# Retention trunk on eight cores: the gate by one Silu on ScalarE, the group norm's reciprocal root by a power on GpSimd

### What is the reference?

```python
q, k, v, g = split(h @ w_in)                 # 4 heads: 256, 256, 512, 512 columns of each
y = retention_forward(q, k, v) + retention_backward(q, k, v)
mu  = mean(y, axis=-1)                       # over the 512 columns of one head
var = mean(square(y - mu), axis=-1)
y = (y - mu) * rsqrt(var + 1e-6)             # per-head group norm
return (silu(g) * y) @ w_out                 # silu(g) = g * sigmoid(g)
```

### What was edited?

The gate is one Silu from the PSUM bank into `SG`; VectorE's product is gone, and what waited for that product (`d_gt`) waits for the Silu (`a_sg`). The reciprocal root of the variance is an addition and a power on GpSimd, two instructions on [128, 2], one after the other. ScalarE's order in a block becomes gate 0, norm 0, norm 1, gate 1. GpSimd's becomes reciprocal root, decayed q, and the two products, where the products stood ahead of the decayed q.

```diff
@@ constants
+        c_eps = view(stz, 928, [2], F32)
+        c_mhalf = view(stz, 936, [2], F32)
...
+            e.memset(c_eps, 1e-6)
+            e.memset(c_mhalf, -0.5).then_inc(g_c, 1)
+            e.wait_ge(g_c, 1)
@@ TensorE: v_tile, qk_unit, gate, mlp_w1 (the last of these four shown)
-                    e.wait_ge(d_gt, 16 * hh + 2 * (b - 1) + i + 1)
+                    e.wait_ge(a_sg, 16 * hh + 2 * (b - 1) + i + 1)
...
@@ ScalarE
-                def sg_first(n, b, i):
+                def gated(n, b, i):
...
                     e.wait_ge(p_g, n + 1)
-                    return mine(e.activation(SG[n % 4], P(i), AF.Exp, scale=-1.0))
...
-                    return mine(e.activation(SG[n % 4], SG[n % 4], AF.Ln, bias=onev))
...
-                    e.activation(SG[n % 4], SG[n % 4], AF.Exp, scale=-1.0).then_inc(a_sg, 1)
...
-                    return mine(e.activation(grs[:, b % 2, :], gmv[:, b % 2, :, 1], AF.Ln, bias=epsv))
...
-                    e.activation(grs[:, b % 2, :], grs[:, b % 2, :], AF.Exp, scale=-0.5).then_inc(a_gr, 1)
+                    e.activation(SG[n % 4], P(i), AF.Silu).then_inc(a_sg, 1)
...
                 for b in range(9):
                     n = 16 * hh + 2 * b
                     if b < 8:
-                        m0 = sg_first(n, b, 0)
...
+                        gated(n, b, 0)
                     if b > 0:
                         normalised(b - 1, 0)
...
                         normalised(b - 1, 1)
                     if b < 8:
-                        m1 = sg_second(n + 1, m1)
-                        sg_third(n + 1, m1)
+                        gated(n + 1, b, 1)
@@ VectorE
             def y_shift(hh, b):
-                e.wait_ge(a_gr, 8 * hh + b + 1)
+                e.wait_ge(g_gr, 8 * hh + b + 1)
...
-            def gated(hh, b, i):
-                n = 16 * hh + 2 * b + i
-                e.wait_ge(a_sg, n + 1)
-                e.tensor_tensor(SG[n % 4], P(i), SG[n % 4], op=ALU.mult).then_inc(d_gt, 1)
...
-                    gated(hh, b, 0)
...
-                    gated(hh, b, 1)
@@ GpSimd
+            def y_rstd(hh, b):
+                n = 8 * hh + b
+                e.wait_ge(d_bn, 2 * n + 2)
+                e.tensor_tensor(grs[:, b % 2, :], gmv[:, b % 2, :, 1], c_eps, op=ALU.add).then_inc(g_gv, 1)
+                e.wait_ge(g_gv, n + 1)
+                e.tensor_tensor(grs[:, b % 2, :], grs[:, b % 2, :], c_mhalf, op=ALU.pow).then_inc(g_gr, 1)
...
             def gated_y(hh, b, i):
                 n = 16 * hh + 2 * b + i
                 e.wait_ge(a_yn, n + 1)
-                e.wait_ge(d_gt, n + 1)
...
                 for b in range(8):
                     if b > 0:
+                        y_rstd(hh, b - 1)
+                    if b < 7:
+                        q_decayed(h, hh, b + 1)
+                    if b > 0:
                         gated_y(hh, b - 1, 0)
                         gated_y(hh, b - 1, 1)
-                    if b < 7:
-                        q_decayed(h, hh, b + 1)
+                y_rstd(hh, 7)
                 gated_y(hh, 7, 0)
                 gated_y(hh, 7, 1)
```

More of the change, by code:

```diff
@@ L235, in build @@
             sem("p_" + n) for n in "tr v qk kt sb sf sc y g o h w2 kv q s av op".split()]
-        a_rs, a_v, a_kz, a_yn, a_sg, a_gr, a_relu, a_exp, a_kv, a_kt, a_qsq, a_krs, a_qrs, a_hc, a_lg, a_x, a_lo = [
-            sem("a_" + n) for n in "rs v kz yn sg gr relu exp kv kt qsq krs qrs hc lg x lo".split()]
-        d_c, d_ut, d_u, d_rope, d_sb, d_sf, d_adt, d_bn, d_nm, d_gt, d_add, d_h, d_kab, d_kt, d_kss, d_qab, d_qss, d_ev, d_oadd, d_osq, \
+        a_rs, a_v, a_kz, a_yn, a_sg, a_relu, a_exp, a_kv, a_kt, a_qsq, a_krs, a_qrs, a_hc, a_lg, a_x, a_lo = [
+            sem("a_" + n) for n in "rs v kz yn sg relu exp kv kt qsq krs qrs hc lg x lo".split()]
+        d_c, d_ut, d_u, d_rope, d_sb, d_sf, d_adt, d_bn, d_nm, d_add, d_h, d_kab, d_kt, d_kss, d_qab, d_qss, d_ev, d_oadd, d_osq, \
             d_fin, d_x, d_hc, d_hz, d_va, d_lo = [sem("d_" + n) for n in (
-                "c ut u rope sb sf adt bn nm gt add h kab kt kss qab qss ev oadd osq fin x hc hz va lo").split()]
-        g_rope, g_qx, g_yg, g_h, g_k, g_kr, g_q, g_qr, g_at = [
-            sem("g_" + n) for n in "rope qx yg h k kr q qr at".split()]
+                "c ut u rope sb sf adt bn nm add h kab kt kss qab qss ev oadd osq fin x hc hz va lo").split()]
+        g_rope, g_qx, g_yg, g_h, g_k, g_kr, g_q, g_qr, g_at, g_gv, g_gr, g_c = [
+            sem("g_" + n) for n in "rope qx yg h k kr q qr at gv gr c".split()]
         m_id, m_dec, m_ct, m_cos, m_sin, m_qkg, m_csa, m_atw, m_tk, m_ux = [
@@ L351, in v_tile @@
                 elif h > 0:
-                    e.wait_ge(d_gt, 16 * hh)
+                    e.wait_ge(a_sg, 16 * hh)
                 elif s > 0:
@@ L545, in mlp_w1 @@
                         if l == 0:
-                            e.wait_ge(d_gt, 16 * (4 * s + 4))
+                            e.wait_ge(a_sg, 16 * (4 * s + 4))
                             e.wait_ge(a_yn, 16 * (4 * s + 4))
@@ L835, in sg_first @@
                     e.wait_ge(p_g, n + 1)
-                    return mine(e.activation(SG[n % 4], P(i), AF.Exp, scale=-1.0))
-                def sg_second(n, m):
-                    e.wait_ge(a_lo, m)
-                    return mine(e.activation(SG[n % 4], SG[n % 4], AF.Ln, bias=onev))
-                def sg_third(n, m):
-                    e.wait_ge(a_lo, m)
-                    e.activation(SG[n % 4], SG[n % 4], AF.Exp, scale=-1.0).then_inc(a_sg, 1)
-                def stat_first(b):
-                    e.wait_ge(d_bn, 2 * (8 * hh + b) + 2)
-                    return mine(e.activation(grs[:, b % 2, :], gmv[:, b % 2, :, 1], AF.Ln, bias=epsv))
-                def stat_second(b, m):
-                    e.wait_ge(a_lo, m)
-                    e.activation(grs[:, b % 2, :], grs[:, b % 2, :], AF.Exp, scale=-0.5).then_inc(a_gr, 1)
+                    e.activation(SG[n % 4], P(i), AF.Silu).then_inc(a_sg, 1)
                 def normalised(b, i):
@@ L867, in retention_head @@
                     if b < 8:
-                        m0 = sg_first(n, b, 0)
[L869 to L876, removed]
+                        gated(n, b, 0)
                     if b > 0:
                         normalised(b - 1, 0)
-                    if b < 8:
-                        m1 = sg_first(n + 1, b, 1)
-                    if b > 0:
                         normalised(b - 1, 1)
                     if b < 8:
-                        m1 = sg_second(n + 1, m1)
-                        sg_third(n + 1, m1)
+                        gated(n + 1, b, 1)
             def retention_out(s):
```

### What did one profiled run look like?

How to read it: one execution, slowest core, us unless ns; L and a number is a source line. 1 busy time by engine, 2 the same in 40 slices (tenths; PEclk the granted TensorE clock), 3 DMA queues, 4 the chain that set the end, 5 groups by cost and what they waited for, 6 DMA issues and landing times.

```text
span 3866.7 us, 59252 instructions; the slowest of 8 cores (3848.1 to 3866.7 us)
## 1 busy us (share of the span) xinstructions
PE 3696.9 (96%) x20082; PEld 1817.3 (47%) x20480; DVE 1599.3 (41%) x2374; ACT 1618.4 (42%) x2827; POOL 1015.1 (26%) x918
## 2 busy tenths in 40 slices
PE   6999988999998999999999999999999899999999
PEld 3444443444445665444444444444444466644444
DVE  5565542233364334222355665432223633342224
ACT  4654442223247885111335544421113488831113
POOL 2454432222133200111224544311112331021111
PEclk9999999999999999999999999999999999999999
DMA  8322169534245222412562212692123443123212
GB/s 186 61 41 46 36 115 198 87 77 95 64 89 94 48 46 50 66 26 40 76 157 52 45 35 46 133 166 48 23 43 60 80 77 58 34 34 61 44 22 88
DMA packets 411426, 275.13 MB, mean 71 GB/s; under 512 B 273792, under 2 KB 370304, under 8 KB 410624
## 3 DMA queue, kind: packets, MB, share of 16 engines
q0 software_dynamic: 96032, 111.16, 19.0%
q1 hardware_dynamic: 315104, 160.17, 18.7%
HBM read 275.46 MB, written 41.94 MB: 82 GB/s over the span
## 4 chain that ended last, share of the span: by engine, by line
PE 85%; issue 3%; DMA 3%; DVE 3%; ACT 3%; SPq 1%; POOL 1%; ACTq 0%; DVEq 0%; POOLq 0%
PE psall L327 80%; PE psall L326 5%; ACT sb_M L990 1%; DMA at_scr<-sb_M 1%; SPq L1603 1%; DMA sb_ring<-ret_w_in 1%; POOL sb_M L1486 1%; DMA sb_uT<-sb_U 1%; DMA sb_M<-yg_scr 1%; DVE sb_M L1092 1%; DVE sb_M L1082 0%; DVE sb_M L1081 0%; PE psall L393 0%; DVE sb_U L1040 0%; DMA sb_uT<-sb_G 0%
## 5 line engine op out<-in xcount | busy, mean ns | idle before, releaser
L327 PE MATMUL psall<-sb_ring,sb_M 128*128 128x512 bf16 x5018 | 1112.5, 380 | 36.4 <-DMA sb_M<-yg_scr 30.9
L327 PE MATMUL psall<-sb_uT,sb_ring 128*128 128x512 bf16 x5009 | 1111.7, 379 | 15.3 <-ACT sb_M L767 7.5
L327 PE MATMUL psall<-sb_ring,sb_uT 128*128 128x512 bf16 x3255 | 808.0, 381 | 13.7 <-DMA sb_uT<-sb_U 4.1
L327 PEld LDWEIGHTS psall<-sb_ring,sb_M 128*128 128x128 bf16 x5120 | 501.6, 98 | 641.8 <-issue 43.3
L327 PEld LDWEIGHTS psall<-sb_uT,sb_ring 128*128 128x128 bf16 x5120 | 499.0, 98 | 609.8 <-issue 14.5
L897 ACT ACTIVATE sb_M<-psall 128x512 f32<-128x512 f32 x512 | 305.1, 597 | 1118.0 <-PE psall L327 1109.3
L1174 DVE TENSOR_TENSOR sb_M<-sb_M,psall 128x1024 f32<-128x1024 f32 x288 | 351.5, 1221 | 675.4 <-PE psall L327 669.8
L990 ACT ACTIVATE sb_M<-psall 128x1024 bf16<-128x1024 f32 x512 | 513.1, 1023 | 59.8 <-PE psall L327 41.4
L1472 POOL TENSOR_TENSOR sb_M<-sb_M 128x512 bf16<-128x512 f32 x256 | 267.3, 1044 | 1003.2 <-ACT sb_M L897 1003.2
L327 PEld LDWEIGHTS psall<-sb_ring,sb_uT 128*128 128x128 bf16 x3328 | 325.2, 98 | 406.5 <-issue 23.4
L1189 DVE TENSOR_TENSOR sb_M<-sb_M 128x512 bf16<-128x512 f32 x256 | 180.2, 704 | 646.1 <-ACT sb_M L897 646.0
(11 more groups left out here) (93 smaller groups left out, 2238.1 us busy)
## 6 DMA issues: line engine op xcount, KB each, us to landing
sb_ring<-mlp_w POOLq DMA_DIRECT2D x64, 1024.0 KB, 13.4
sb_M<-x SPq DMA_DIRECT2D x64, 512.0 KB, 5.3
sb_ring<-ret_w_in POOLq DMA_DIRECT2D x16, 1024.0 KB, 12.4
yg_scr<-sb_M SPq DMA_DIRECT2D x128, 128.0 KB, 1.8
y<-sb_M SPq DMA_DIRECT2D x32, 512.0 KB, 4.0
sb_ring<-ret_w_in POOLq DMA_DIRECT2D x16, 512.0 KB, 14.0
sb_ring<-ret_w_out POOLq DMA_DIRECT2D x8, 1024.0 KB, 9.3
sb_ring<-attn_w_in POOLq DMA_DIRECT2D x6, 1024.0 KB, 10.7
```

The costliest lines, as they stand in the source:

```text
L327: return e.matmul(out, w, x, start=start, stop=stop)
```

### How fast was the old version?

| | |
|---|---|
| three timed runs, us | 3867.65, 4424.26, 4462.36 |
| profiled execution: its time, us | 3868.57 |
| profiled execution: span of the slowest core (core 6), us | 3866.7 |
| PE busy | 3696.9 us, 96% |
| ACT busy | 1618.4 us, 42% |
| DVE busy | 1599.3 us, 41% |
| POOL busy | 1015.1 us, 26% |
| chain that ended last | PE 85%, issue 3%, DMA 3%, DVE 3%, ACT 3% |
| TensorE's granted clock, mean of the eight cores | 0.993 to 0.995 |

### What did the forecast say?

The prediction took TensorE to bound the kernel where the change acts. The heads' waits (3.6 us) and the two seams (3.2 us) summed to some 7 us of 3868, giving 3861 us, with a range of 3849 to 3878 us.

### Did it help?

New time over old: 0.9977, so close to no change.

The changed kernel takes 3862.2 us (median of 27 runs) where the kernel before takes 3877.5 us (27 runs). In some executions of every kernel part of the chip ran at a lower granted clock: the ratios leave out those that lost more than 1 to 1.5% by it, the means of core spans leave out all of them, so that the ratio and the span of one experiment can disagree by up to some 0.4%. The ratio here is 0.9977, with a 95% interval of 0.9967 to 0.9987. That is a gain of 0.23%, or 5 to 13 us of 3870; the means behind it are 3870.3 us (16 runs) and 3861.4 us (23 runs). The profiled executions took 3868.57 and 3859.18 us.

What follows compares the result with a forecast made beforehand.

Steps and rivals of the forecast that it cites:

- TensorE bounds the kernel, a block has no idle time: Where the change acts: gate tile pairs of a head start 7.35 us apart on TensorE, with no idle time between.
- The wait of 0.45 us once a head goes: 3.6 us: TensorE's wait for ScalarE's norm ahead of a head's last y tile is expected gone: 8 x 0.45 = 3.6 us.
- The loads are issued 1.6 us sooner at each of two seams, 3.2 us: Transposing loads into the product with `w_out`: about 2 us earlier, less some 0.4; two seams give 2 x 1.6 = 3.2 us.
- 0.4 us: At the seam: the amount by which addition and power on GpSimd may exceed ScalarE's two steps, some 0.4 us.
- ScalarE changes tables, but has idle time there: On ScalarE: function tables will have to change around each Silu, but it has idle time there; no size given.
- GpSimd can take 2.5 us more a block; a power of several us would end near 3990 us: GpSimd carries 2.29 + 2.5 us of each 7.35 us block; power and addition can take up to 2.5 us and hide.
- the slower outcome: At 4.5 us for the pair, GpSimd sets blocks at about 9.3 us, ending near 3990; slower by over 2%: 0.05.
- The sum: Whole kernel: the wait's 3.6 us and the seams' 3.2 us make some 7 us of 3868, a fifth of a per cent.

### Why was the prediction right?

**The main cause.** The kernel is 0.23% faster because a gate tile leaves its PSUM bank by one ScalarE instruction instead of three and a VectorE product. That tells in two places: TensorE's last y tile of each of the eight heads, 0.61 us sooner, 4.9 us in all, and the loads for the product with `w_out`, issued 3.2 us sooner over the two sequences. At a head's end the last y tile waits for ScalarE's normalising pass, which had to stand behind the exp, ln, exp of a gate tile; it started 4.03 us after the last gate pair and starts 2.85 us after it now. As for the loads: VectorE works in order, and its statistics of a head's last y tile stood behind a product that waited for exp, ln, exp. In the last head of each sequence GpSimd's final product, and with it the loads that TensorE next waits for, hang on these statistics. They ended 3.17 us after the product's start before the change and 1.28 us after it now; the loads went out 8.37 and 8.66 us after it before and go out at 6.9 us now. With the statistics alone put ahead of the product, and nothing else changed, they went out at 6.59 and 6.86 us. That shows the cause of the late seam. It also shows what the Silu is needed for: in that kernel the product held the bank, each block of 7.34 us grew by 0.28 us, and the time rose by 0.5%.

**"TensorE bounds the kernel, a block has no idle time."** Right. Blocks start 7.34 us apart before and after, and 150 us less work on ScalarE bought nothing there.

**"The wait of 0.45 us once a head goes: 3.6 us."** Right that it goes: 3.65 us (mean of the cores) before, none after. The size was somewhat low: the ends of the heads gave 0.61 us each, 4.9 us in all. The Silu takes the wait away, since the normalising pass no longer stands behind three gate passes. With only the root moved to GpSimd it started 4.13 us after the gate pair and 4.25 us of waits remained; with only VectorE's statistics put ahead of the gate product it started at 4.03 us, as before. The root on GpSimd is needed beside the Silu: with the Silu and the root as ln and exp on ScalarE the pass started only 5.19 us after the gate pair, and the waits grew to 11.2 us. No run changed ScalarE's or GpSimd's order alone; GpSimd's new order was in the kernel with only the root moved, and gained nothing there.

**"The loads are issued 1.6 us sooner at each of two seams, 3.2 us."** Right: the issue moved by 1.46 and 1.74 us, 3.2 us in sum. The product with `w_out` shrank by 2.1 us each time in the first trace of the change, but by 0.5 and 1.2 us in one taken later on another chip, so that what the seam gave is known to some 2 us only. The parts held: the statistics end 1.9 us sooner (forecast 2), and addition and power on GpSimd cost 0.49 us more than ScalarE's two steps (from the last statistics to VectorE's shift 1.28 us in place of 0.79). For this the forecast had 0.4 us without a row behind it; that it came so close is luck. When GpSimd's last product was made 12.07 us later, TensorE waited 21.7 us more over the two seams for 24.1 us of delay.

**"ScalarE changes tables, but has idle time there."** Half right. The tables do not change around each Silu, of which there are 128: nothing else in a block needs another table, so there are 16 loads more than before, two a head, of 1283 ns each. The Trainium skill, "ScalarE: Activation LUTs", section "What ACT_TABLE_LOAD costs", gives that figure, and this trace agrees. It adds a drain of about 1380 ns, 2.66 us for a switch; here a switch took 1.31 us, from the end of the Silu at 537.98 us to the ln at 539.29. The 16 loads cost TensorE nothing: its waits for ScalarE's copies of v, which stand behind one of the two, sum to 7.35 us before and after. Idle time on ScalarE is no general licence. With the root back on ScalarE there are 128 such loads; one of them falls ahead of each head's last y tile, and the span rose to 7.3 us above the kernel before.

**"GpSimd can take 2.5 us more a block; a power of several us would end near 3990 us."** The pair used 0.88 us of the room and hid; the larger cost was not put to the test. The power takes 0.69 us and the addition 0.19 us, and GpSimd still waits 1.55 us for the statistics in each block. The condition of the slower outcome, 4.5 us for the pair, was not met.

**The sum.** 7 us of 3868 were forecast, 3861 us; the profiled execution took 3859.18 us. The two places give 4.9 + 3.2 = 8.1 us in the trace. The mean span fell by 7.5 us (one execution of before), the mean time by 9 (interval 5 to 13). Repeated on another chip, the mean span fell by 5.6 us, with a ratio of 1.0005 that is unclear by itself. That the kernel is faster rests on the first comparison and on the traces, which agree; the size is good to a few microseconds only, so that a forecast this close is partly luck.

### What carries over to other kernels?

When one engine is at its limit, look for the seams where it waits for the end of a chain, and follow the chain back through the queues: an instruction that stands between a late input and a short one costs more than its own duration. Before moving it back, ask what else it frees; here it freed a PSUM bank, and the swap lost some 16 us in the blocks to gain 3.6 at the seams. A shorter way out of the bank served both. And when a new function needs another ScalarE table, move the small functions that would force it back and forth to another engine in the same change.

### What did the runs show of the hardware?

VectorE's shift on [128, 2] (the instruction that makes the bias of the normalising pass), 160 ns in every block before, takes about 1030 ns in most blocks after. Timeline of all engines, core 3 of after:

```profile
503.42 2.28 POOL L1397 TENSOR_TENSOR sb_M<-sb_M 128x512 bf16<-128x512 bf16 x2
503.56 1.03 DVE L1092 SCALAR_TENSOR_TENSOR sb_st<-sb_st 128x2 f32<-128x2 f32 x1 [1.28 <-POOL sb_st L1405]
...
504.74 1.45 ACT L848 ACTIVATE sb_M<-psall,sb_st 128x512 f32<-128x512 f32 x2 [1.13 <-DVE sb_st L1092]
```

GpSimd's first product of two (mean 1161 ns) ends at about 503.42 + 1.16 = 504.58, and the shift at 504.59; with no product beside it, in a head's last block, it takes 160 ns. The Trainium skill, "SBUF — State Buffer", section "Who interferes with whom", has the rule: a VectorE instruction with two SBUF inputs contends with a GpSimd instruction that reads SBUF, and the later one waits for the end of the earlier. The trace agrees, by its times, and so does the run with the root back on ScalarE: there GpSimd is idle when the shift starts (its decayed q ends at 501.95 us, the shift starts at 503.27), and the shift takes 160 to 163 ns in all 64 blocks. The change placed the shift right behind the start of that product. It delays ScalarE's norm by 0.87 us in a block, which costs nothing here, since TensorE does not wait for it.

A table load on ScalarE takes 1.28 us with about 0.02 us behind it: in the kernel with the root back on ScalarE it ran from 537.99 to 539.27 us and the ln began at 539.29. It does not always use the idle time of a wait. With GpSimd's last product of a head 12 us late, ScalarE sat idle for 4.29 us, until VectorE's instruction ended at 304.41 us for which its next ACTIVATE waits; only then did the load run, from 304.48 us, and it lengthened the late chain by its 1.28 us.
